# Normed x blocks turned by transposing DMA transfers in the key and value projections of a decoder block

## What was changed

From the second tile on, SyncE turns each normed block `xnb[b]` with a transposing DMA straight into `hT`, on the queue of the x loads and one or two issues behind them; VectorE multiplies `hT` by `g1col` in place, one instruction of 128x2048 for each block. TensorE has transposes in the first tile alone. The guards of `xnb` (who may write it again) and of the memory used later pass from TensorE's count to the transfers' semaphores.

```diff
+        s_xd = [sem("x_turned%d" % b) for b in range(4)]
...
+            def turn_x(n):
+
+                oi, b = n // 4, n % 4
+                e.wait_ge(s_xn, n + 1)
+                if oi >= 4 and b == 0:
+                    e.wait_ge(s_f, oi - 3)
+                e.dma_start(out=hT[oi % 4][:, :, b * 128:(b + 1) * 128], in_=xnb[b][:], transpose=True).then_inc(s_xd[b], 16)
+
             for n in range(4 * NT):
                 tt, b = ORDER[n // 4], n % 4
                 src, r0 = (x_own, tt * 512) if tt < NCH else (x_ext, (tt - NCH) * 512)
                 if n >= 2:
                     e.wait_ge(s_xn, n - 1)
                 e.dma_start(out=xin[n % 2][:], in_=src[r0 + b * 128:r0 + (b + 1) * 128, :]).then_inc(s_x[n % 2], 16)
+                if n >= 6:
+                    turn_x(n - 2)
+            turn_x(4 * NT - 2)
+            turn_x(4 * NT - 1)
...
@@ TensorE @@
                 for i in range(8):
                     by_token("v", oi, i // 4, i % 4, hTt)
-                    if oi + 1 < NT:
-                        x_transpose(oi + 1, i // 2, i % 2)
...
@@ VectorE @@
-                if oi >= 1:
-                    e.wait_ge(s_tr, 8 * (oi - 1) + 2 * b + 2)
+                if oi == 1:
+                    e.wait_ge(s_tr, 2 * b + 2)
+                elif oi >= 2:
+                    e.wait_ge(s_xd[b], 16 * (oi - 1))
                 e.tensor_scalar(out=xnb[b][:], in0=xin[n % 2][:], scalar1=st4[:, 4 + b:5 + b], scalar2=None, op0=ALU.mult).then_inc(s_xn, 1)
 
-            def hT_from_psum(oi):
+            def hT_scale(oi, b):
+
+                e.wait_ge(s_xd[b], 16 * oi)
+                col = hT[oi % 4][:, :, b * 128:(b + 1) * 128]
+                e.tensor_tensor(out=col, in0=col, in1=g1col[:].unsqueeze(2).to_broadcast([128, KC, 128]), op=ALU.mult).then_inc(s_hT, 2)
+
+            def hT_from_psum():
...
                 if nxt:
-                    hT_from_psum(oi + 1)
+                    for b in range(4):
+                        hT_scale(oi + 1, b)
```

More of the change, by code:

```diff
@@ L511, in _ @@
                 e.dma_start(out=xin[n % 2][:], in_=src[r0 + b * 128:r0 + (b + 1) * 128, :]).then_inc(s_x[n % 2], 16)
+                if n >= 6:
+                    turn_x(n - 2)
+            turn_x(4 * NT - 2)
+            turn_x(4 * NT - 1)
             e.wait_ge(s_xn, 4 * NT)
-            e.wait_ge(s_tr, 8 * NT)
+            for b in range(4):
+                e.wait_ge(s_xd[b], 16 * (NT - 1))
             for dst, src in ((lng_b[:], lng_d[0:1, :].partition_broadcast(128)), (lnb_b[:], lnb_d[0:1, :].partition_broadcast(128)),
@@ L630, in bank_free, with x_transpose @@
                     e.wait_ge(s_evD if use_by[n - 4] == "D" else s_evA, use_cnt[n - 4])
-            def x_transpose(oi, b, half):
-                n = 8 * oi + 2 * b + half
-                e.wait_ge(s_xn, 4 * oi + b + 1)
+            def x_transpose(b, half):
+                n = 2 * b + half
+                e.wait_ge(s_xn, b + 1)
                 if n >= 2:
@@ L681, in _ @@
             for i in range(8):
-                x_transpose(0, i // 2, i % 2)
+                x_transpose(i // 2, i % 2)
             for oi in range(NT):
@@ L1113, in x_norm @@
                 rsqrt(st4[:, 4 + b:5 + b], st4[:, b:b + 1], 1, None)
-                if oi >= 1:
-                    e.wait_ge(s_tr, 8 * (oi - 1) + 2 * b + 2)
+                if oi == 1:
+                    e.wait_ge(s_tr, 2 * b + 2)
+                elif oi >= 2:
+                    e.wait_ge(s_xd[b], 16 * (oi - 1))
                 e.tensor_scalar(out=xnb[b][:], in0=xin[n % 2][:], scalar1=st4[:, 4 + b:5 + b], scalar2=None, op0=ALU.mult).then_inc(s_xn, 1)
-            def hT_from_psum(oi):
+            def hT_scale(oi, b):
[3 more added lines that the diff above has]
+            def hT_from_psum():
                 for b in range(4):
                     for half in range(2):
-                        e.wait_ge(s_tr, 8 * oi + 2 * b + half + 1)
-                        e.tensor_tensor(out=hT[oi % 4][:, half * 8:half * 8 + 8, b * 128:(b + 1) * 128],
+                        e.wait_ge(s_tr, 2 * b + half + 1)
+                        e.tensor_tensor(out=hT[0][:, half * 8:half * 8 + 8, b * 128:(b + 1) * 128],
                                         in0=psb(PS_T[half])[:, 0:1024].rearrange("p (c t) -> p c t", c=8),
@@ L1150, in _ @@
                 x_norm(0, b)
-            hT_from_psum(0)
+            hT_from_psum()
             for oi, tt in enumerate(ORDER):
```

## What the kernel has to compute

```python
def rmsnorm(x, g):
    xf = x.astype(jnp.float32)
    y = xf * lax.rsqrt(jnp.mean(xf * xf, axis=-1, keepdims=True) + EPS)
    return (y * g.astype(jnp.float32)).astype(x.dtype)

# D_MODEL 2048, SEQ 4096, 8 attention heads and 8 gMLP heads of 128, D_FF 8192
h = rmsnorm(x, norm_mix_g[l])
z = jnp.einsum('bsd,de->bse', h, w_in[l])          # q, k, v, forget logits, zu, zv
...
attn = forgetting_attention(q, k, v, log_f)
gm = chunked_spatial_gating(zu, zv, ln_g, ln_b, w_s, b_s)
x = x + concat(rmsnorm(attn), rmsnorm(gm)) @ w_out[l]
h2 = rmsnorm(x, norm_ffn_g[l])
a = relu(h2 @ w_ff1[l])
x = x + (a * a) @ w_ff2[l]
return rmsnorm(x, norm_final_g)
```

## Baseline

| what | value |
|---|---|
| median of 3 runs | 3516.19 us |
| the profiled execution's own time | 3524.41 us |
| its span, slowest core (core 2) | 3522.8 us |
| TensorE busy in the span | 3172.4 us (90%) |
| granted TensorE clock, mean of core 2 | 0.956 |
| first stage's transposes, L639, whole span | 512, busy 44.1 us, idle before 101.0 us |
| load of one x block (own chunks), issue to landing, median | 11.2 us |
| one eviction into hT (128x1024), L1122 | 1.22 us |

### One profiled run, no edit

One profiled execution on the slowest core, in us unless ns is written; L12 is line 12 of the kernel. 1 busy time (PEld: TensorE's weight loads), 2 busy tenths in 40 slices (PEclk: granted clock), 3 DMA queues, 4 the chain that ended last, 5 costly groups with the idle time before them and its releaser, 6 DMA issues.

```text
span 3522.8 us, 47870 instructions; the slowest of 8 cores (3424.6 to 3522.8 us)
## 1 busy us (share of the span) xinstructions
PE 3172.4 (90%) x15459; PEld 1477.3 (42%) x15767; DVE 1502.2 (43%) x2916; ACT 837.3 (24%) x1253; POOL 778.8 (22%) x723
## 2 busy tenths in 40 slices
PE   4998879997943589999999999999999999999998
PEld 2444434443411234444444444444444444444443
DVE  4444341224753343344344555535566563522123
ACT  1121110011223123233013443401445450210010
POOL 0000000000001013444002665500577770000000
PEclk9999989998966799999999999999999999999999
DMA  9698879998938448997645544364644436454443
GB/s 202 133 150 151 147 121 148 144 120 91 116 67 218 94 134 175 221 213 179 243 148 195 180 168 167 130 232 159 213 151 180 151 127 230 168 191 144 151 160 120
DMA packets 191617, 566.31 MB, mean 161 GB/s; under 512 B 10128, under 2 KB 149520, under 8 KB 162320
## 3 DMA queue, kind: packets, MB, share of 16 engines
q1 hardware_dynamic: 62304, 420.59, 35.6%
q0 software_dynamic: 97008, 96.50, 24.5%
q10 hardware_dynamic: 32064, 46.14, 4.0%
HBM read 613.51 MB, written 121.70 MB: 209 GB/s over the span
## 4 chain that ended last, share of the span: by engine, by line
PE 77%; DMA 13%; DVE 5%; issue 4%; SPq 1%; ACT 1%; DVEq 0%; ACTq 0%; POOL 0%; POOLq 0%
PE ps L867 24%; PE ps L852 22%; PE ps L649 9%; PE ps L659 7%; PE ps L740 3%; PE ps L768 3%; DMA wring<-wb_ff 3%; PE ps L815 3%; PE ps L817 3%; DMA xin<-x_own 2%; DMA MTs<-mst 2%; DMA Fqb<-F_d 2%; DMA W<-w_in 1%; DMA xin<-x_ext 1%; DMA MTs<-ast 1%
## 5 line engine op out<-in xcount | busy, mean ns | idle before, releaser
L852 PE MATMUL ps<-h2T,wring 128*128 128x512 bf16 x4016 | 944.0, 381 | 27.3 <-DMA wring<-wb_ff 15.8
L867 PE MATMUL ps<-wring,aT 128*128 128x512 bf16 x4006 | 921.6, 379 | 8.1 <-DMA wring<-wb_ff 3.4
L1494 POOL TENSOR_TENSOR acc<-acc,Pb 128x512 f32<-128x512 f32 (+3 forms) x552 | 620.4, 1124 | 504.7 <-ACT Pb L987 297.8
L1281 DVE SCALAR_TENSOR_TENSOR Tb<-ps,Fqb 128x512 f32<-128x512 f32 (+3 forms) x640 | 414.9, 650 | 612.0 <-PE ps L740 492.9
L852 PEld LDWEIGHTS ps<-h2T,wring 128*128 128x128 bf16 x4096 | 401.1, 98 | 506.9 <-issue 38.3
L867 PEld LDWEIGHTS ps<-wring,aT 128*128 128x128 bf16 x4096 | 399.4, 98 | 478.1 <-issue 11.3
L987 ACT ACTIVATE Pb<-Tb,NEGF 128x512 bf16<-128x512 f32 (+3 forms) x512 | 347.8, 681 | 537.5 <-DVE Tb L1281 486.4
L649 PE MATMUL ps<-hT,W 128*128 128x512 bf16 x2004 | 444.1, 380 | 6.3 <-issue 2.4
L659 PE MATMUL ps<-W,hT 128*128 128x512 bf16 x1490 | 355.2, 392 | 10.2 <-DMA W<-w_in 6.4
L1382 DVE TENSOR_TENSOR x<-ps,x 128x512 f32<-128x512 f32 x256 | 176.1, 688 | 363.8 <-PE ps L867 362.5
L1355 DVE TENSOR_TENSOR aT<-rtmp 128x512 bf16<-128x512 f32 x256 | 226.9, 886 | 212.7 <-ACT rtmp L1049 212.6
(11 more groups left out here) (127 smaller groups left out, 1617.7 us busy)
## 6 DMA issues: line engine op xcount, KB each, us to landing
wring<-wb_ff SPq DMA_DIRECT2D x128, 2048.0 KB, 8.6
wb_ff<-w_ff POOLq DMA_DIRECT2D x32, 2048.0 KB, 42.4
wring<-wb_out SPq DMA_DIRECT2D x16, 2048.0 KB, 12.8
W<-w_in POOLq DMA_DIRECT2D x10, 2048.0 KB, 39.9
xin<-x_ext SPq DMA_DIRECT2D x16, 1024.0 KB, 9.8
xin<-x_own SPq DMA_DIRECT2D x16, 1024.0 KB, 11.2
x<-x_own SPq DMA_DIRECT2D x4, 4096.0 KB, 17.3
out<-ost ACTq DMA_DIRECT2D x12, 1024.0 KB, 5.9
```

The costliest lines, as they stand in the source:

```text
L852: ins = e.matmul(ps[n % 2][:], lhsT=slot[:, c, j * 128:(j + 1) * 128], rhs=h2T[:, c, :], start=(c == 0), stop=(c == KC - 1))
L867: ins = e.matmul(ps[6 + n % 2][:], lhsT=aT[fg % 2][:, c, b * 128:(b + 1) * 128], rhs=slot[dg][:, c, 0:512], start=(c == 0), stop=(c == 15))
L1281: e.scalar_tensor_tensor(out=Tb[g % NTB][:, 0:N], in0=ps[s_bank[s_no["S", g]]][:, 0:N], scalar=SCALE, in1=Fqb[u % 2][:, c0:c0 + N], op0=AL ...
L1494: e.tensor_tensor(out=acc[u % 2][:, c0:c0 + N], in0=acc[u % 2][:, c0:c0 + N], in1=pb, op=ALU.add).then_inc(s_acc, 1)
```

## Measured

Change in run time: +3.2%.

The changed kernel is slower: its executions against those of the kernel before give a ratio of 1.0319 (95% interval 1.0279 to 1.0359), which on 3515 us is 112 us. Its executions took 3610.2, 3630.2 and 3649.8 us, the profiled one 3610.23 us with a span of 3608.7 us on core 0.

A forecast was written before the change was run, and what follows sets the result against it. It took a first-stage chain of loads, norms and transfers restarting each tile as the bound: about 82 us a period where slow tiles take 75, about 45 us more over seven tiles, giving 3560 us, range 3455 to 3680.

The forecast's parts named there:

- The change removes both, so at most 87 us: First stage, seven tiles: TensorE's 36.2 us of transposes and 50.9 us idle before them vanish, saving at most 87 us.
- 6.4 us alone: Queue of the x loads: one 512 KB transposing transfer, 2,048 runs of 256 bytes at 50 ns each over 16 engines.
- About 10 us: Queue of the x loads: one transposing transfer beside the casts, which hold the engines 54.1% of the stretch.
- 10 turn ahead of it ... 10 turn: A tile's period: first block's transfer ahead of the fourth block's load, and the last block's transfer, 10 us each.
- 82 us for a slow tile: First stage: period summed from loads, transfers, square, norm and scaling, about 82 us where slow tiles took 75.
- a 21 us load and an 11 us load: A tile's period: fourth block's load, 21 us, and next tile's load ahead of the last transfer, up to 11 us.
- The early tiles, which it spared: First stage: early tiles have shorter loads, included in about 45 us more over seven tiles.
- The stages behind should keep their time: Everything after the first stage: no change in time expected.
- The strongest way to the other side: First stage: transfers cost engines 2 or 3 us, loads ahead landed, period about 63 us, most of 87 us gained, near 3445 us.

## Afterwards

### Why the prediction missed the size

**Main cause.** In the first stage (keys, values and forget logits of eight tiles) the change made each normed block of x pass through a transposing transfer that lands 24.7 us after its issue in the median (core 0). Four of these go one behind the other and must fit between the first norm inside a tile (15.5 us into it in the tile read) and the next tile; they don't while weights are cast from DRAM to DRAM beside them. TensorE waited 165.8 us for the transposed blocks hT at the start of six tiles, and the stage ended 101 us later (704.2 against 602.9 us, medians of the cores). On core 0 the account closes: these 165.8 us and 19.1 us of waits for ScalarE's evictions replace the 87 us saved, and the matmuls behind the waits, run in part at a lower granted clock, took some 16 us more (29.2 to 30.4 us for 128 of them instead of 27.8); together 114 us, as the stage's ends differ between the two cores read (719.9 against 605.4 us). When the norms were made one tile earlier the stage ended at 605.8 us and the kernel took 0.9986 (0.9944 to 1.0028) of the time before, though on three cores the transfers landed in nearly the time that they took in the changed kernel (20.5 to 24.7 us against 21.0 to 23.6). That isolates the lead that the chain of transfers has. The same transfers issued into spare memory, with TensorE still transposing, cost 1.0031 (0.9979 to 1.0083): neither the traffic nor the held queue is the cause by itself.

**The direction: right.** The forecast was 3560 us with 55% for slower; the ratio of 1.0319 on 3515 us is 3627 us, inside the range of 3455 to 3680. The size was missed: 44 us more were forecast, and 112 us were measured.

**"The change removes both, so at most 87 us" (TensorE's transposes, and its idle time before them): right as a bound.** Both vanished. With the casts moved behind the stage the change does gain, 26 us (518.1 against 543.8 us at the stage's end on the same four cores), with TensorE busy 456 of 458 us.

**A transfer takes "6.4 us alone": near as work, not as time to landing.** It was worked out from the time of the stores' packets. By the difference of the queue's share with and without the transfers they cost the 16 engines 161 us, 5.7 us each; but even with no casts beside them they landed 9.9 us after their issue in the median.

**"About 10 us" for a transfer beside the casts: this step failed.** Measured were 24.7 us to landing in the median, and 14.8 us on SyncE's queue, during which nothing else could be issued there. Without casts it was 9.9 us to landing. The error was to scale the work of one transfer by the engines' share. That the casts lengthen the backlog of all that is queued, and not only the work of one transfer, fits these numbers; no run isolates it. The Trainium skill, page "DMA: Bandwidth & Descriptors", section "Issuing engines are not separate DMA queues", says that transfers issued by different engines run on the same DMA engines and interleave, and that spreading the issue saves only sequencer time. The trace agrees in the main: with the x loads moved to ScalarE's queue the transfers landed no earlier (22.0 us against 21.0 in the median of core 4) and the stage ended at 699 us against 701 us on the same four cores, at most 16 us less if its first tile, which ended 14 us later, is left out.

**"10 turn ahead of it ... 10 turn": the count failed as well.** The prediction calls such a transfer a turn. Two turns were put into the period of a tile, and the other two weren't charged. In the tile of core 0 that starts at 286.78 us all four lie in series, 58.7 us between the issue of the first and that of the last, which was issued 26 us after its block was ready. The seven periods were 85.8 us in the mean on core 0 (60.78 to 661.05 us), against 69.8 us before (60.04 to 548.82 us, core 2). The forecast was 82 us for a slow tile, and the last four took 90 to 98 us. That it missed by no more is luck: it charged a 21 us load and an 11 us load that the trace mostly has beside the turns, and this made up for part of what the turns were under-priced. The early tiles, which it spared, rose as much: the second and third period took 85 and 82 us where the kernel before had 63 and 66.

**"The stages behind should keep their time": nearly.** From the stage's end to the span's end the median core took 22 us less than before (2880 against 2902 us). 19 of them lie in the query and gMLP projections; TensorE's wait for the gated product there fell from 52.4 us (core 2 before) to 35.3 us (core 0 after). Why the later start helps wasn't isolated.

**The strongest way to the other side**, turns that cost the engines 2 or 3 us, with the loads landed and periods of about 63 us: no run showed its price: a transfer cost the engines 5.7 us, and even without casts it took 4.2 us to landing at the least and 9.9 us in the median. Periods of 57 us came without casts all the same, with four such transfers fitting into a tile.

**What stays open.** Replacing the transposing transfers by plain copies ended the stage at 680.4 us, 24 us earlier, with nearly the same landing time, and the program took 3557 and 3565 us, less than those 24 us explain. The rest lies behind the first stage, where the median core took 2848 us instead of 2880, 16 of these 32 us between the last gMLP gating matmul and the first matmul of the output projection. Why isn't known; with the transposition left out that kernel also computes other values.

### What to carry to other kernels

Before a transform is moved from a compute engine to a DMA queue, lay out the chain in time: how much lead there is, from the first input that can start a transfer to its consumer, and how many transfers go in series there. Cost each by its landing time under the traffic of that very stage, not by its share of the engines. If the lead is too short, the cure here was more lead (norms one tile ahead gave back 98 us), not another queue (2 us, at most 16). The same transfers with nobody waiting for them cost this stage 18 us and the whole kernel nothing measurable, at a DMA share of 1.05.

### What the runs showed of the hardware

- A transposing transfer of 128x2048 bf16 holds its issuing queue far longer than a plain copy with the same rows: 14.8 us against 0.6 us in the median beside casts, 6.0 us without casts. With the plain copy the loads behind it were held instead, for 20 to 25 us in the tile read (2.9 to 7.6 us in the cores' medians of the later 16 loads, against 0.4 to 0.6 us in the changed kernel), and the copies landed in 19.1 to 25.8 us (the cores' medians), the transposing transfers in 21.0 to 24.9 us.
- A transposing transfer of 512 KB is 2,080 packets here. By the difference of the queue's share it took 5.6 to 5.7 us of the 16 engines, and the plain copy with the same rows 2.9 us: about twice, while the time to landing hardly differed.
- After waits of up to 31.5 us TensorE's granted clock in the stage was 0.86 instead of 0.95, and 1.00 where it never waited. The first 32 matmuls behind a gap took 9.68 us instead of 6.94 us: in the nearly idle 31.5 us ahead of them (345 to 376.5 us, core 0) the granted clock was 0.54, in the next 9.5 us 0.72, and then 1.00.
